# Finishing the last expert step column half by column half, and splitting the next layer's first units one at a time

### Which function is being tuned?

```python
def first_block(...):
    ...
    hn = rmsnorm(h, norm_ffn[i])
    h = h + hierarchical_moe(hn, ...)       # 32 experts, 2 per token
    return rmsnorm(h, final_norm)

# in hierarchical_moe, for each block of tokens of one expert:
    return (silu(xb @ w_gate[e]) * (xb @ w_up[e])) @ w_down[e]
    ...
    out = jnp.zeros((n, d), jnp.float32).at[row_token].add(ys * row_gate[:, None])

# second_block, first layer:
    xn = rms_norm(x, norm_w[layer])
    q, k, v, z, f_logit = jnp.split(xn @ w_in, [...], axis=-1)
```

### What does the change do?

The last step (chunk 3) is loaded as two column halves for all four experts instead of two pairs of experts with all columns. The first half signals its own semaphore. TensorE computes column half 0, scatters it, then column half 1, and scatters that; ScalarE evicts both, and VectorE adds each pair as it comes. `moe_done` is raised twice. The transposes of the first half of the columns wait for the first, those of the second half, and the loads of later weight blocks, for the second.

The first weight block of fox0 is loaded in three pieces (chunks 0 to 3, 4 and 5, 6 and 7). ScalarE and VectorE alternate between a unit of weights and a pair of token chunks. The last quad stands outside the loops of ScalarE and VectorE. Elsewhere, two load semaphores are merged into one.

```diff
@@ last_loads
+            if c == STEPS_DOWN - 1:
+                return [(halves[n].rearrange("p (e f) -> p e f", e=QUAD), last_v[q, c][:, :, n * BLK:(n + 1) * BLK]) for n in (0, 1)]
@@ loads of fox0
+            def put_behind_experts(n, w, col):
+                i = n % SLOTS
+                sp.wait_ge(*released(n - SLOTS))
+                slot, v = slot_whole(i), w[:, col:col + BLK].rearrange("(c p) n -> p c n", p=P)
+                sp.dma_start(slot[:, 0:4, :], v[:, 0:4, :]).then_inc(s["columns_loaded"], 16)
+                for c in (4, 6):
+                    sp.dma_start(slot[:, c:c + 2, :], v[:, c:c + 2, :]).then_inc(ready[i], 16)
...
-                        sp.wait_ge(s["moe_done"], 1)
+                        sp.wait_ge(s["moe_done"], 2)
@@ ScalarE, start of fox0
-                    high(n + 3)
-                    x_highs(name, range(4))
-                    act.wait_ge(s["moe_done"], 1)
+                    for b in range(4):
+                        high(n + min(b, 2) + 1)
+                        x_highs(name, (b,))
+                    act.wait_ge(s["moe_done"], 2)
@@ ScalarE, act_quad
-                act.wait_ge(used, base + MOE_STEPS)
+                act.wait_ge(used, base + MOE_STEPS - 1)
                 af(m_y[:, 0, :], bank[3][:], ACT.Copy).then_inc(s["moe_ya"], 1)
+                if last:
+                    act.wait_ge(used, base + MOE_STEPS)
+                    af(m_y[:, 1, :], bank[4][:], ACT.Copy).then_inc(s["moe_yd"], 1)
@@ VectorE, end of the last quad
+            def last_quad_end():
+                for n in (0, 1):
+                    for t in range(NT):
+                        dve.wait_ge(s["moe_scat"], (NQ - 1) * 4 + 2 * n + t + 1)
+                        dst = x_res[:, t, n * BLK:(n + 1) * BLK]
+                        x = v.tensor_tensor(dst, bank[LAST_BANKS[2 * t + n]][:], dst, ALU.add)
+                    if n == 0:
+                        x.then_inc(s["moe_done"], 1)
+                x.then_inc(s["moe_acc"], 1)
@@ VectorE, start of fox0
-                    low(n + 2)
-                    x_lows(name, range(4))
-                    low(n + 3)
+                    for b in range(4):
+                        x_lows(name, (b,))
+                        low(n + min(b, 2) + 1)
                     final_norm_tokens()
@@ TensorE, turn_x
-                        pe.wait_ge(s["moe_done"], 1)
+                        pe.wait_ge(s["moe_done"], half + 1)
@@ TensorE, last quad
+                if by_chunk:
+                    w = wait_slot(q, STEPS_UP + 2)
                     for n in (0, 1):
                         for e in range(QUAD):
-                            x = down(c, n, e, expert_of(w, e)[:, n * BLK:(n + 1) * BLK])
+                            down(2, n, e, expert_of(w, e)[:, n * BLK:(n + 1) * BLK])
+                    unread(24, 2)
+                    pe.wait_ge(s["last_columns"], 16)
+                    w = wait_slot(q, STEPS_UP + 3, True)
+                    for e in range(QUAD):
+                        x = down(3, 0, e, w[0][:, e * BLK:(e + 1) * BLK])
                     x.then_inc(release, 1)
+                    pe.wait_ge(s["moe_gtc"], it + 2)
+                    pe.wait_ge(s["moe_xg"], g * 2 + 4)
+                    pe.wait_ge(s["moe_ya"], it + 1)
+                    for k in (0, 2):
+                        scatter(k, LAST_BANKS)
+                    w = wait_slot(q, STEPS_UP + 3)
+                    for e in range(QUAD):
+                        x = down(3, 1, e, w[1][:, e * BLK:(e + 1) * BLK])
+                    x.then_inc(release, 1)
+                    pe.wait_ge(s["moe_yd"], it + 1)
+                    for k in (1, 3):
+                        scatter(k, LAST_BANKS)
+                    return
```

More of the change, by code:

```diff
@@ L58 @@
 TURN = MOE_STEPS // 2
+LAST_BANKS = (5, 0, 3, 1)
 LATER_RING = [j for j in range(MOE_STEPS) if LATER_BUFFERS[j] == "ring"]
@@ L276, in build @@
         s = {n: sem(n) for n in (
-            "x_loaded", "columns_loaded", "vec_loaded", "vec_late_loaded", "small_loaded", "late_loaded", "fnorm_loaded", "out_stored", "ring_used",
+            "x_loaded", "columns_loaded", "vec_loaded", "small_loaded", "late_loaded", "fnorm_loaded", "out_stored", "ring_used",
             "pool_chain", "consts_ready",
@@ L301, in build @@
             "rt_done", "rt_step", "rt_mask", "rt_rank", "rt_passes", "moe_sel", "moe_sg", "moe_gath", "moe_xg", "moe_tanh",
-            "moe_h", "moe_gt", "moe_gtc", "moe_ht", "moe_htc", "moe_ya", "moe_yd", "moe_scat", "moe_acc", "moe_done",
+            "moe_h", "moe_gt", "moe_gtc", "moe_ht", "moe_htc", "moe_ya", "moe_yd", "moe_scat", "moe_acc", "moe_done", "last_columns",
             "fall_moved", "fox_s", "fox_l", "fox_e", "fox_p", "fox_t", "fox_tc", "fox_o", "fox_oc",
@@ L550, in _ @@
                     if l == "fox0" and i == 1:
-                        sp.wait_ge(s["moe_done"], 1)
+                        sp.wait_ge(s["moe_done"], 2)
                     if l == "ssd" and i == 0:
                         put_first(w_of[l], col)
+                    elif l == "fox0" and i == 0:
+                        put_behind_experts(RING_BASE[l] + i, w_of[l], col)
                     else:
@@ L592, in _ @@
                         sp.sem_inc(s["sp_turn"], 1)
-                        for dst, src in (moe_loads(halves, q, j) if j < MOE_STEPS - 2 else last_loads(halves, q, j - STEPS_UP)):
-                            sp.dma_start(dst, src).then_inc(done, 16)
+                        loads = moe_loads(halves, q, j) if j < MOE_STEPS - 2 else last_loads(halves, q, j - STEPS_UP)
+                        for h, (dst, src) in enumerate(loads):
+                            sp.dma_start(dst, src).then_inc(s["last_columns"] if (j, h) == (MOE_STEPS - 1, 0) else done, 16)
                     sp.wait_ge(s["rt_passes"], 1)
@@ L716, in high @@
                         act.wait_ge(s["columns_loaded"], 16)
+                    elif UNIT_BASE["fox0"] <= u < UNIT_BASE["fox0"] + 2:
+                        act.wait_ge(s["columns_loaded"], 32)
                     else:
@@ L851, in _ @@
             x_highs("ssd", (0, 1))
-            load_vectors(VEC_B, staged[1], s["vec_late_loaded"])
+            load_vectors(VEC_B, staged[1], s["vec_loaded"])
             high(1)
@@ L940, in _, with act_quad @@
             x.then_inc(s["rt_step"], 1)
-            def act_quad(it, used, base):
+            def act_quad(it, used, base, last=False):
                 act.wait_ge(used, base + STEPS_UP - 2)
@@ L955, in _ @@
             passes = act.value_load(count_i[0:1, 0:1], min_val=1, max_val=T // CAP)
-            with act.Fori(0, NQ) as q:
+            with act.Fori(0, NQ - 1) as q:
                 act_quad(q, s["ring_used"], q * MOE_STEPS)
+            act_quad(NQ - 1, s["ring_used"], (NQ - 1) * MOE_STEPS, True)
             with act.If(passes > 1):
@@ L1766, in _ @@
             passes = dve.value_load(count_i[0:1, 0:1], min_val=1, max_val=T // CAP)
-            with dve.Fori(0, NQ) as q:
+            with dve.Fori(0, NQ - 1) as q:
                 dve_quad(q, q, q, s["ring_used"], q * MOE_STEPS)
                 dve_quad_end(q, s["ring_used"], q * MOE_STEPS)
+            dve_quad(NQ - 1, NQ - 1, NQ - 1, s["ring_used"], (NQ - 1) * MOE_STEPS)
+            last_quad_end()
             with dve.If(passes > 1):
@@ L2491, in first_steps @@
                 if m == 2:
-                    pe.wait_ge(s["vec_loaded"], 16 * (len(VEC_A) - 1))
-                    pe.wait_ge(s["vec_late_loaded"], 16 * len(VEC_B))
+                    pe.wait_ge(s["vec_loaded"], 16 * (len(VEC_A) - 1 + len(VEC_B)))
                     tr(bank[3][:, 0:NA], cm[0:NA, 0, 0:P], ident[0:NA, 0:NA])
@@ L2702, in pe_quad, with scatter @@
                                     x.then_inc(release, 1)
[L2703 to L2706, removed]
+                def scatter(k, banks=(5, 6, 3, 4)):
+                    t, n = k // 2, k % 2
+                    mm(bank[banks[k]][:], m_gt[:, t * P:(t + 1) * P], m_y[:, n, :],
+                       start=True, stop=True).then_inc(s["moe_scat"], 1)
+                if by_chunk:
+                    w = wait_slot(q, STEPS_UP + 2)
                     for n in (0, 1):
                         for e in range(QUAD):
-                            x = down(c, n, e, expert_of(w, e)[:, n * BLK:(n + 1) * BLK])
-                    x.then_inc(release, 1)
+                            down(2, n, e, expert_of(w, e)[:, n * BLK:(n + 1) * BLK])
[4 more added lines that the diff above has]
+                        x = down(3, 0, e, w[0][:, e * BLK:(e + 1) * BLK])
+                    x.then_inc(release, 1)
+                    pe.wait_ge(s["moe_gtc"], it + 2)
[11 more added lines that the diff above has]
+                    return
                 pe.wait_ge(s["moe_gtc"], it + 2)
@@ L2716, in pe_quad @@
                 for k in range(4):
-                    t, n = k // 2, k % 2
-                    mm(bank[[5, 6, 3, 4][k]][:], m_gt[:, t * P:(t + 1) * P], m_y[:, n, :],
```

(10 more changed lines are left out.)

### What did one profiled run look like?

How to read it: one execution, slowest core, us unless ns; L and a number is a source line. 1 busy time by engine, 2 the same in 40 slices (tenths; PEclk the granted TensorE clock), 3 DMA queues, 4 the chain that set the end, 5 groups by cost and what they waited for, 6 DMA issues and landing times.

```text
span 1257.1 us, 19033 instructions
## 1 busy us (share of the span) xinstructions
PE 1100.1 (88%) x7747; PEld 824.4 (66%) x7747; DVE 645.1 (51%) x1279; ACT 441.2 (35%) x693; POOL 8.3 (1%) x36
## 2 busy tenths in 40 slices
PE   8999989998585767576768999999999999999998
PEld 7999866644141313131325789898779988878896
DVE  6887488511101010101011866867577976666685
ACT  5554434100000000000001656546446663256563
POOL 1000000000000000000000000000000000000000
PEclk9999999999887978887889999999999999999999
DMA  9575345799999999999999975243524550056600
GB/s 296 156 271 202 134 151 201 310 423 421 421 421 421 422 422 422 422 422 422 422 421 355 298 224 182 100 168 134 194 75 139 197 135 4 1 134 211 225 1 34
DMA packets 96727, 314.68 MB, mean 250 GB/s; under 512 B 16900, under 2 KB 19195, under 8 KB 72331
## 3 DMA queue, kind: packets, MB, share of 16 engines
q1 hardware_dynamic: 93584, 310.78, 65.2%
q0 software_dynamic: 352, 2.11, 0.4%
q10 hardware_dynamic: 2714, 0.71, 0.3%
HBM read 312.52 MB, written 1.06 MB: 249 GB/s over the span
## 4 chain that ended last, share of the span: by engine, by line
PE 64%; DMA 24%; DVE 5%; ACT 3%; issue 2%; SPq 2%; ACTq 0%; DVEq 0%
DMA hnT<-in_w_down 13%; DMA hnT<-in_w_gate 11%; PE bank L2360 8%; PE bank L2369 8%; PE bank L2364 8%; PE bank L2342 6%; PE bank L2346 6%; PE bank L2349 6%; PE bank L2667 5%; PE bank L2690 3%; PE bank L2650 1%; SPq L587 1%; PE bank L2275 1%; PE bank L2796 1%; DVE w_l L1271 1%
## 5 line engine op out<-in xcount | busy, mean ns | idle before, releaser
L1271 DVE TENSOR_TENSOR w_l<-ring,w_h 128x1024 fp32r<-128x1024 f32 x204 | 246.2, 1221 | 81.9 <-ACT w_h L721 80.7
L721 ACT ACTIVATE w_h<-ring 128x1024 fp32r<-128x1024 f32 x204 | 213.9, 1057 | 164.0 <-PE bank L2349 84.8
L2360 PE MATMUL bank<-w_h,hnT_h 128*128 128x512 f32 x480 | 135.1, 403 | 6.3 <-ACT hnT_h L816 2.1
L2369 PE MATMUL bank<-w_l,hnT_h 128*128 128x512 f32 x480 | 129.4, 391 | 2.0 <-DVE w_l L1271 2.0
L2364 PE MATMUL bank<-w_h,hnT_l 128*128 128x512 f32 x480 | 128.9, 390 | 0.0
L2667 PE MATMUL bank<-ring,cm 128*32 128x512 f32 x688 | 94.1, 685 | 36.3 <-DMA ring<-in_w_up 35.4
L2369 PEld LDWEIGHTS bank<-w_l,hnT_h 128*128 128x128 f32 x480 | 89.6, 188 | 22.8 <-DVE w_l L1271 3.8
L2360 PEld LDWEIGHTS bank<-w_h,hnT_h 128*128 128x128 f32 x480 | 86.6, 189 | 25.7 <-issue 3.8
L2364 PEld LDWEIGHTS bank<-w_h,hnT_l 128*128 128x128 f32 x480 | 90.2, 188 | 20.0
L1736 DVE SCALAR_TENSOR_TENSOR cm<-cm,bank 128x512 f32<-128x512 f32 x8 | 5.5, 687 | 162.6 <-ACT cm L944 162.6
L2667 PEld LDWEIGHTS bank<-ring,cm 128*32 128x32 f32 x688 | 24.4, 123 | 98.0 <-issue 95.6
(11 more groups left out here) (457 smaller groups left out, 1590.0 us busy)
## 6 DMA issues: line engine op xcount, KB each, us to landing
ring<-in_w_up SPq DMA_DIRECT2D x56, 1024.0 KB, 20.6
ring<-in_w_down SPq DMA_DIRECT2D x34, 1024.0 KB, 18.6
ring<-in_fox_w_in SPq DMA_DIRECT2D x32, 1024.0 KB, 11.7
ring<-in_w_gate SPq DMA_DIRECT2D x30, 1024.0 KB, 17.3
ring<-in_w_in SPq DMA_DIRECT2D x21, 1024.0 KB, 10.3
cm<-in_w_gate SPq DMA_DIRECT2D x16, 1024.0 KB, 16.7
cm<-in_w_down SPq DMA_DIRECT2D x14, 1024.0 KB, 17.6
ring<-in_gla_w_in SPq DMA_DIRECT2D x12, 1024.0 KB, 6.8
```

The lines of the kernel that those rows point to most:

```text
L721: af(part(w_h, u, width), w, ACT.Copy).then_inc(s["high_ready"], 1)
L1271: v.tensor_tensor(part(w_l, u, width), w, part(w_h, u, width).bitcast(F32), ALU.subtract).then_inc(s["low_ready"], 1)
L2360: mm(dst, hnT_h[:, k, tt], wh[:, j, :], start=(first and k == ends[0]), stop=False)
L2369: x = mm(dst, hnT_h[:, k, tt], wl[:, j, :], start=False, stop=(last and k == ends[1]))
```

### How fast was the old version?

| what | before |
|---|---|
| median of 3 runs | 1260.39 us (1257.93 to 1260.75) |
| profiled execution, its span | 1257.1 us |
| TensorE matmuls busy | 1100.1 us (88%) |
| VectorE busy | 645.1 us (51%) |
| ScalarE busy | 441.2 us (35%) |
| memory read | 312.52 MB, 249 GB/s over the span |
| share of DMA in the chain that ended last | 24% |

### What did the forecast say?

It took the path through the last quad's tail into the next layer's first projection as binding, with VectorE's splitting delaying the fifth unit's low part: 1260.39 + 1.4 = 1261.8 us, range 1258.6 to 1263.8.

### Did it help?

Run time went up by 0.56%.

The changed kernel takes 1267.22 us in the median of 8 runs (1262.56 to 1270.12); the kernel before, timed beside it, took 1260.57 us (1257.93 to 1261.77). The ratio is 1.0056 with a 95% interval of 1.0045 to 1.0067: slower. The profiled execution took 1267.64 us, its span is 1265.8 us, 8.7 us longer than the span before. The traces differ by more than the medians because the profiled execution of the kernel before was a short one: its span of 1257.1 us goes with a time of about 1259 us (a time is some 1.8 us above its span), while five of that kernel's eight timed runs took 1260.39 to 1261.77 us and three 1257.93 to 1258.47.

What follows compares the result with a forecast made beforehand.

Steps and rivals of the forecast that it cites:

- 1.4 us more: First projection of the next layer: norm chain begins at about 698.85 instead of 697.41 us, with nothing later recovering it.
- The last add comes about 0.7 us later: Tail of the last quad: the 1.02 us eviction wait is paid about twice, less 0.37 us saved.
- the 0.37 us for which TensorE no longer waits for weights: Last expert step: filler matmuls end at 683.05 us, so earlier first-half weights save at most 0.37 us.
- The first transposes follow the last scatter: Start of next layer: transposes begin at 690.6 us without the last add; first token high part at about 692.15.
- 0.8 us of turning and 0.75 of splitting: First token pair: estimated times from transposes beginning at 690.6 us to the first token high part at about 692.15.
- VectorE then has 6.7 us of work: Ahead of the norm chain: 3.22 + 2.36 + 1.21 us of splitting, 6.7 with overlaps, including two moved low parts.
- TensorE's early start: First projection unit: starts about 1 us earlier than 694 us, but this only lengthens TensorE's wait for VectorE.
- 710.0 us: Next layer's first projection: forecast time of the fifth unit's low product, moved from 708.60 us.
- Nothing later gives it back: Rest of the stage: the 1.4 us delay is not recovered; forecast no measurable change, leaning slower.
- The strongest way to a slower time: Next weight blocks: late halved loads delay the fifth unit's high part, about 2.5 us more, 1264.3; slower by over 0.2%: 0.17.

### Why was the prediction wrong?

**What was measured, and the main cause.** The forecast was 1.4 us more, and no measurable change. The change costs 6.65 us in the median (1260.57 to 1267.22) and 8.7 us between the two profiled executions. Of these 8.7 us, 5.28 arise where it acts, 4.55 of them between the last residual add and the norm's scales of the next layer; the other 3.4 lie in a layer that it does not touch (below). There VectorE idles 2.89 us after the add, where it had not idled at all. That makes TensorE wait 2.42 us for the fifth unit's low part, and behind that wait the clock falls to 1.2 GHz, which costs 1.66 us more. Two parts of the change together make the idle time. The new order gives VectorE nothing to do before the first token pair is split; and TensorE's conditional behind the experts, during which a packet of instructions arrives and which is no longer hidden, delays the transposes by 1.83 us. With the splitting order of before put back alone, this stretch lost 0.59 us; with TensorE's conditional left out alone, 0.92 us; with both edits at once, nothing. The whole kernel with both edits took 1.0027 times the time of before instead of 1.0056, so order and conditional together are about half of the loss in the median.

**Step by step.**

- *The last add comes about 0.7 us later: a second eviction wait, less the 0.37 us for which TensorE no longer waits for weights.* The sum came out, 0.73 us (690.86 to 691.59), but partly by luck, as a term was missing. From the first product of the last step to the last add it took 8.21 us instead of 7.43. The 0.37 us were saved, but 0.4 us had been lost a step earlier, where TensorE waited 0.91 us for a product of VectorE instead of 0.47. All four profiles with the column halves and the peeled loops show this longer wait (0.91 to 0.92 us), and none of the four without; why was not isolated. In two further executions of the kernel before there was no wait for the last weights to save, and against those the last add came 1.2 us later, counted from the same two matmuls near 670 us, ahead of the last expert steps (21.71 against 20.52 and 20.54 us).
- *The first transposes follow the last scatter, and the first token high part is done at 692.15 us.* This is the step that failed. The transposes could start without the last add, as said, but TensorE was not ready: it idled 1.83 us at the conditional, and VectorE's first token split began at 694.53 us. The old rows could not show this price, because the conditional lay under four queued scatter products and the adds behind them. With the conditional left out, VectorE's first token split began 1.57 us after the last scatter product ended (689.40 to 690.97), as the forecast's 0.8 us of turning and 0.75 of splitting had it; from the same two matmuls near 670 us to the norm's scales that kernel then took 1.69 us more than before (49.59 against 47.90 us), near the forecast 1.4.
- *VectorE then has 6.7 us of work, the moved weight units among it, and TensorE's early start is lost in its wait.* Right: 6.55 us, and putting the old order back brought VectorE's idle time down from 2.89 to 0.51 us. As the start was wrong, the norm chain moved by 3.7 us instead of 1.4, and the fifth unit's low product came at 712.26 instead of 710.0 us. These 2.26 us, the 1.4 of the forecast and 1.62 us of lower clock behind it (10.84 us from that product to the norm's scales, 9.22 before) make up the 5.28.
- *Nothing later gives it back.* True, and it got worse: this is the second step that failed, as the sum had no term for it. A longer wait of TensorE was priced at its own length; here it brought the lower clock. With waits of 1.05 and 2.42 us on the fourth and the fifth unit the clock fell, and again with 1.06 and 2.45 us (the new order alone in the kernel before); with 1.05 and 1.76 us (the changed kernel without the conditional), or with one wait of 1.54 us (with the old order), it did not. With both put right it fell behind a wait of 1.95 us ahead of the first unit. The Trainium skill, "TensorE: Matmul & The Clock Gate", section "What's actually happening", states that a clock gate in front of the array follows how busy the engine has lately been; the falls behind the longer waits in these rows agree with that.
- *The strongest way to a slower time was late loads for the second weight block.* That was not it: the wait at 712.26 us ended on VectorE, and with order and conditional undone, the loads still split, the stretch took 26.92 us against 26.96 before.

**What stays open.** The other 3.4 us of the profiled difference lie near 1070 us, where the granted clock was 0.58 and then 0.50 over 9 us, and 1.00 in three executions of the kernel before. The instructions there are the same. All five profiled executions with a part of the change show a fall, one of them (the one without the conditional) with TensorE only 0.2 us later there than in the first profile of the kernel before; one of the repeats of that kernel was 0.4 us later and showed none. So lateness alone does not explain it, and what sets it off is not known. Nor is it shown that the kernel before never falls there: its three profiled executions have spans of 1257.0 to 1257.4 us, and none of its five runs of 1260.39 to 1261.77 us was profiled. The shortest run of the changed kernel has a span of 1260.7 us, so some executions may escape one or both falls, but no profile shows one.

### What carries over to other kernels?

Work that an engine does while it waits is free, and moving it behind the wait makes it part of the path: before reordering, look at what fills each engine's wait. A conditional that is never entered was free here only while enough queued work stood between TensorE's last wait and it, four scatter products; splitting the last batch in two left two and took that cover away. Where TensorE already waits for 1.5 us, price a longer wait with the clock it may lose as well: here a wait of 2.42 us was followed by a loss of 1.66 us.

### What did the hardware show that was not expected?

A conditional that skips its body cost TensorE 1.83 us of idle time. From the last wait to the next matmul it took 3.8 us (688.93 to 692.75), of which 2.9 us follow the one packet of instructions; with the conditional left out there was no gap. And the lower clock does not always cost time: with order and conditional both undone four matmuls from 695.80 us took 1.83 us instead of 1.21, but that stretch ended in the slack ahead of the fifth unit, and 26.92 us were needed from the last add to the norm's scales, against 26.96 before.
